# A streaming encoder step on 8 cores: float32 operands in place of 16-bit halves for the products with 72 moving columns

## The chip, the cores and the metric

The kernel runs on the 8 cores of one Trainium2 chip, all with the same program and each with its own tokens. No core exchanges anything with another. The metric is the time on the device of the slowest core, in microseconds. Three runs of the kernel before took 523.78 to 525.74 us, median 524.43.

## The reference

One layer of a trunk for two groups of tokens: a prompt of 512 tokens and a decode group of 64, D = 1024, with a memory of 256 tokens. All is float32.

```python
h = rmsnorm(x, norm_mix_pre)
u, q, k, v, g_s, g_a = split(h @ w_in)           # 1024, 1024, 256, 256, 1024, 1024
y = ssm(u)                                        # 64 groups x 16 channels, 64 complex states each
y = gelu(y + ssm_d * u);  y = y * sigmoid(y @ w_glu)
att = band_attention(q, k, v)                     # own chunk of 64 and two chunks before, ALiBi, sinks
mixed = sigmoid(g_s) * (y @ p_ssm) + sigmoid(g_a) * (att @ p_att)
x = x + rmsnorm(mixed @ w_out)
mk, mv = rmsnorm(mem) @ w_xk, rmsnorm(mem) @ w_xv
x = x + rmsnorm(cross_attention(rmsnorm(x) @ w_xq, mk, mv) @ w_xo)
x = x + rmsnorm(relu(rmsnorm(x) @ w_ff1) ** 2 @ w_ff2)
```

The outputs are x for every token, the window's keys and values, the last states of the recurrence and the memory's keys and values.

## The kernel before

**Tokens.** A core owns 64 prompt tokens and 8 decode tokens, the 72 columns (`OWN`) of all products of its own. For the states and keys that come from earlier tokens it also projects four tiles of 128 tokens to U, and some of them to K and V. For those and for the memory's K and V the token tiles are the wide operand.

**Weights.** All weights are cut into 164 slabs of 128 x 1024 float32 (512 KB), used once each, in the order of `ORDER`: U 8, V 2, K 2, Q 8, GS 8, GA 8, PATT 8, GLU 8, PSSM 8, OUT 8, MK 8, XQ 8, MV 8, XO 8, FF1 32, FF2 32. SyncE issues their loads in that order into a ring of 12 buffers, to which the stages that end add more (`MORE`). A load into a used buffer waits until TensorE has done with the slab in it (`slab_done`). The tokens, tables, stores and the memory's tiles are issued on the same queue in between.

**Splitting.** Each weight is used as two 16-bit parts. The high part is the upper half of the float32 as it lies there, read as bf16. For the low part VectorE (`lows`, L780) or GpSimd (`lows`, L400) subtracts the high part from the weight and writes the rest as f16 over the lower half, 128 x 1024 elements per slab. `ON_POOL` says which engine does which slab: 88 slabs go to VectorE, 76 to GpSimd. VectorE's are placed by hand between its other work. GpSimd does its own as they land, between its other tasks.

**Products of 72 columns.** `tile` (L1164 to L1175) makes one output of 128 features x 72 tokens from one slab: for each of 8 blocks of 128 rows, a load of 128x128 weights and a matmul of 72 columns for each pair of parts. Three pairs are used where the moving operand is f16 high and low (`four=False`: Q, GS, GA, XQ, FF1), four where it is bf16 high and f16 low (PATT, GLU, PSSM, OUT, XO, FF2). So the moving operand is split too: ScalarE copies it to the high part (oH, attH, yH, ygH, mixH, xH, xaH, fH), and VectorE subtracts to the low part (attL, yL, ygL, mixL, xL, xaL, fL), and TensorE waits for the low part. oH and oL are ScalarE's copies of hH and hL. The bank of a tile is one of three; ScalarE or VectorE empties it (`emptied`).

**Order.** The program of each engine is written out by hand:

1. U for five token tiles, the tables of the recurrence (powers on GpSimd), then on VectorE the recurrence over 64 steps: per step two products (L889) and four additions (L895) on 32 elements each. 50 steps come first, with subtractions for V, K and Q between them, while TensorE does V, K, Q and the attention scores (L1315).
2. VectorE takes the row maxima (L911 to L917). Then come 16 rounds of two pairs: TensorE turns a table (L1343), ScalarE copies it, TensorE multiplies it with U (L1357), VectorE multiplies and sums (L952, L942) and does one of the last recurrence steps. At the end of each of the first 12 rounds TensorE makes one gate tile (`gate_tile`).
3. Probabilities turned and multiplied with V (L1371 to L1396), the last two gate tiles, PATT 0 to 3, the state products for y (L1420, L1422), PATT 4 to 7, GLU, PSSM, OUT.
4. MK with the first norm's sums in between, XQ, scores over memory, MV, values (L1506), XO.
5. The norm chain (`sub_layer`: L1073 to L1113 on VectorE, sums over partitions with L1449 on TensorE, roots on ScalarE), FF1 with relu and square, FF2, the last norm, the store.

Of the kernel before, what the change touches and what calls it, by code (L numbers as in the profile page):

```python
# [62 lines left out]
for t_ in range(NSLAB):  # L63
    if t_ in MORE:
# [66 lines left out]
def build(nc, a):  # L131
    ctx = ExitStack()
    with ctx:
# [46 lines left out]
        ga, attH, attL, oH, oL, O_END = row(  # L180
            o, ("gate_a", full), ("attH", full, BF16), ("attL", full, F16), ("oH", full, F16), ("oL", full, F16))
# [30 lines left out]
        sq2, o2, xH, xL, xq, psc, o = row(SUB0, ("sq2", full), ("o2", full), ("xH", full, F16), ("xL", full, F16), ("xq", full),  # L212
                                          ("psc", [P, 3, NMEM]))
# [3 lines left out]
        yd, y, yH, yL, yg, ygH, ygL, mix, MIX_END = row(  # L217
            U0, ("yd", full), ("y", full), ("yH", full, BF16), ("yL", full, F16), ("yg", full), ("ygH", full, BF16),
            ("ygL", full, F16), ("mix", full))
        mixH, mixL, xaH, xaL, px0, px1, px2, o = row(  # L220
            MIX_END, ("mixH", full, BF16), ("mixL", full, F16), ("xaH", full, BF16),
            ("xaL", full, F16), ("px0", [P, 2, P]), ("px1", [P, 2, P]), ("px2", [P, 2, P]))
# [4 lines left out]
        fH, fL, f0, f1, *relu, tsum, _ = row(B0, ("fH", [P, FF // P, OWN], BF16), ("fL", [P, FF // P, OWN], F16), ("f0", [P, OWN]), ("f1", [P, OWN]),  # L227
                                          *[(f"relu{i}", [P, OWN]) for i in range(RELUS)], ("tsum", [P, 2, OWN]))
# [14 lines left out]
        f = [f0, f1]  # L243
        ps = ctx.enter_context(nc.psum_tensor("ps", [P, 8, 512], F32))

        def sem(name):
# [11 lines left out]
        (const_ready, sum_ready, o_ready, sq_ready, ss_ps, root_ready, h_full, h_high, h_low, u_ps, u_cp, dt_ready, angle_ready, trig_ready, tabs_clear, c_part_ready,  # L258
         bbar_ready, c_ready, b_ready, bt_ps, bt_cp, ut_ps, ut_cp, bu_ps, bu_cp, p_ready, turn_ps, turn_cp, m_ps, m_read, m_sum, own_done, smp_done,
         ch_ready, hp_ready, inject_ready, y_ps) = map(sem, (  # L260
             "const_ready", "sum_ready", "o_ready", "sq_ready", "ss_ps", "root_ready", "h_full", "h_high", "h_low", "u_ps", "u_cp", "dt_ready",
             "angle_ready", "trig_ready", "tabs_clear", "c_part_ready", "bbar_ready", "c_ready", "b_ready", "bt_ps", "bt_cp", "ut_ps", "ut_cp", "bu_ps", "bu_cp",
             "p_ready", "turn_ps", "turn_cp", "m_ps", "m_read", "m_sum", "own_done", "smp_done", "ch_ready", "hp_ready", "inject_ready", "y_ps"))
        (v_cp, gates_ready, den_ready, qs_ready, sc_ps, negm_ready, exp_ready, esink_ready, prob_ready, pt_ps, pt_cp, pv_ps, pv_cp, atth_ready, att_ready,
         yd_ready, gelu_ready, yh_ready, yl_ready, yg_ready, ygh_ready, ygl_ready, mix_ready, mixh_ready, mixl_ready, mv_cp, xs_ps, xm_ready,
         xe_ready, xp_ready, xt_ps, xt_cp, xv_ps, xah_ready, xal_ready, f_ready, fh_ready, fl_ready,
         part_ready, total_ps, total_root, sub_ready, hf_ready, hh_ready, hl_ready, out_ready, y_done, sq2_ready) = map(sem, (
             "v_cp", "gates_ready", "den_ready", "qs_ready", "sc_ps", "negm_ready", "exp_ready", "esink_ready", "prob_ready", "pt_ps", "pt_cp", "pv_ps", "pv_cp",
             "atth_ready", "att_ready", "yd_ready", "gelu_ready", "yh_ready", "yl_ready", "yg_ready", "ygh_ready", "ygl_ready",
             "mix_ready", "mixh_ready", "mixl_ready", "mv_cp", "xs_ps", "xm_ready", "xe_ready", "xp_ready", "xt_ps", "xt_cp", "xv_ps",  # L270
             "xah_ready", "xal_ready", "f_ready", "fh_ready", "fl_ready", "part_ready", "total_ps",
             "total_root", "sub_ready", "hf_ready", "hh_ready", "hl_ready", "out_ready", "y_done", "sq2_ready"))
# [41 lines left out]
        def _(sp):  # L314
# [5 lines left out]
            def tokens(n):  # L320
                if n >= 2:
                    sp.wait_ge(h_low, n - 1)
                src = a["x_own"] if n == OWN_T else a["x_tiles"][n - 1]
                sp.dma_start(x_stage[n % 2][:, :, 0:COLS[n]], src).then_inc(x_loaded[n], 16)
# [25 lines left out]
            for t in range(RING, NSLAB):  # L350
# [22 lines left out]
                if t == SLAB["XQ", 0] - 1:  # L373
                    sp.wait_ge(slab_done, SLAB["PSSM", 7] + 1)
                    sp.wait_ge(mixl_ready, 8)
                    sp.wait_ge(stored, 16 * 5)
# [100 lines left out]
        def _(act):  # L477
# [5 lines left out]
            def norm_squares(n):  # L483
# [4 lines left out]
                s_.activation(sq[:, :, 0:c], x_stage[n % 2][:, :, 0:c], ACT.Square).then_inc(sq_ready, 1)  # L488
# [7 lines left out]
            def norm_high(n):  # L496
                act.wait_ge(h_full, n + 1)
                copy(h_of(hH, n), x_stage[n % 2][:, :, 0:COLS[n]]).then_inc(h_high, 1)
# [154 lines left out]
            for dst in (attH, q):  # L653
                copy(dst[:, :, 0:CH], ps[:, 3, :].rearrange("p (i t) -> p i t", i=8))
                last = copy(dst[:, :, CH:OWN], ps[:, 7, 256:256 + 64].rearrange("p (i t) -> p i t", i=8))
            last.then_inc(atth_ready, 1)
# [8 lines left out]
            act.wait_ge(gelu_ready, 1)  # L665
            copy(yH[:], y[:]).then_inc(yh_ready, 1)
# [995 lines left out]
```

## Time and profile before

| | |
|---|---|
| median of three runs | 524.43 us |
| profiled execution, slowest core (core 2), first to last instruction | 519.3 us |
| what lies around that span, against the median | 5.1 us |
| spans of the eight cores | 511.5 to 519.3 us |
| TensorE busy (matmuls / weight loads) | 72% / 56% |
| VectorE, GpSimd, ScalarE busy | 80%, 57%, 26% |
| subtractions on VectorE / GpSimd | 88, 125.7 us / 76, 204.2 us |
| read from memory | 94.20 MB |

The profile gives spans and no total of its own for the profiled execution, so its own time is taken as the span, and 5.1 us stand between it and the median. PE is TensorE's matmuls and PEld its weight loads, DVE VectorE, ACT ScalarE, POOL GpSimd. A busy share is an average over stages with different limits, and a matmul's record is longer than the distance to the next, because they are pipelined; distances are read from starts or from counts in a stretch. The granted clock is given as a share of 2.4 GHz; it is 1.0 or 0.5 (1.2 GHz) at any moment.

### The profile page before, as it was taken

The page shows a single profiled execution, that of the slowest core. Times are in us where ns is not written, and L with a number is a line of the kernel's source. Part 1 is how long each engine was busy: PE and PEld are TensorE (multiplying, and loading weights), DVE is VectorE, ACT ScalarE, POOL GpSimd, SP SyncE. Part 2 cuts the span into 40 slices and gives each one's busy share as a digit, 9 for nine tenths or more (in the row PEclk, how much of TensorE's full clock was granted, in tenths as well). Part 3 has the DMA queues.
Part 4 walks back from the last instruction along what each step waited for, and adds up shares of the span by engine and source line. Part 5 has one row for each costly group of instructions (what it writes and reads, how often), then busy time and mean ns, then how long its engine had stood idle before and what let it go on. Part 6 is the DMA issues. An engine that isn't in the chain of part 4 may idle for free.

```text
span 519.3 us, 12912 instructions; the slowest of 8 cores (511.5 to 519.3 us)
## 1 busy us (share of the span) xinstructions
PE 371.4 (72%) x5462; PEld 292.2 (56%) x5462; DVE 417.0 (80%) x873; ACT 133.4 (26%) x354; POOL 297.6 (57%) x194
## 2 busy tenths in 40 slices
PE   0676959381971688399999657599998736774995
PEld 0333544130661566276899657589546726764995
DVE  4786298999999949999865789969690788999982
ACT  4135841210010255133302303212302233341000
POOL 3499999955167301924432453756696634534990
PEclk9989879877795869788699887889998958799898
DMA  7970100066182527230266999996999999999100
GB/s 190 318 249 2 41 1 0 0 194 208 42 254 112 160 69 210 92 124 1 79 210 232 289 326 339 337 308 241 274 309 347 258 329 333 325 319 351 68 5 24
DMA packets 28601, 98.28 MB, mean 189 GB/s; under 512 B 4480, under 2 KB 5376, under 8 KB 28032
## 3 DMA queue, kind: packets, MB, share of 16 engines
q1 hardware_dynamic: 28544, 97.47, 58.2%
q8 instruction: 43, 0.70, 0.5%
q14 instruction: 14, 0.11, 0.1%
HBM read 94.20 MB, written 3.25 MB: 188 GB/s over the span
## 4 chain that ended last, share of the span: by engine, by line
DVE 48%; PE 36%; issue 7%; ACT 4%; DMA 3%; SPq 1%; DVEq 0%; ACTq 0%
PE ps L1173 19%; DVE own_s L895 12%; DVE raw L780 9%; DVE pp_own L889 6%; DVE x_stage L790 5%; PE ps L1493 4%; DMA raw<-in_slabs 3%; PE ps L1420 2%; DVE mb L952 2%; DVE fL L1141 2%; DVE r_b L942 2%; PE ps L1506 2%; DVE mem_x L790 2%; PE ps L1263 1%; DVE rroot L788 1%
## 5 line engine op out<-in xcount | busy, mean ns | idle before, releaser
L400 POOL TENSOR_TENSOR raw<-raw 128x1024 f16<-128x1024 f32 x76 | 204.2, 2699 | 163.2 <-DMA raw<-in_slabs 163.2
L780 DVE TENSOR_TENSOR raw<-raw 128x1024 f16<-128x1024 f32 x88 | 125.7, 1484 | 2.1 <-DMA raw<-in_slabs 2.1
L1218 PE MATMUL ps<-raw,hH 128*128 128x512 f16 (+3 forms) x160 | 56.0, 417 | 20.4 <-DVE hL L808 20.3
L895 DVE TENSOR_TENSOR own_s<-own_s,pp_own 128x32 f32<-128x32 f32 x252 | 69.6, 331 | 0.0
L1173 PE MATMUL ps<-xH,raw 128*128 128x72 f16 x640 | 36.1, 207 | 14.0 <-issue 9.1
L1173 PEld LDWEIGHTS ps<-xH,raw 128*128 128x128 bf16 (+1 forms) x640 | 35.5, 106 | 11.1 <-issue 6.0
L1218 PEld LDWEIGHTS ps<-raw,hH 128*128 128x128 f16 (+1 forms) x160 | 17.1, 107 | 43.9 <-DVE hL L808 21.5
L1173 PE MATMUL ps<-fH,raw 128*128 128x72 bf16 x512 | 35.8, 203 | 4.8 <-DVE raw L780 2.9
L1173 PE MATMUL ps<-xL,raw 128*128 128x72 f16 x320 | 35.8, 207 | 2.7 <-issue 2.7
L1173 PEld LDWEIGHTS ps<-fH,raw 128*128 128x128 bf16 (+1 forms) x512 | 35.4, 102 | 3.3 <-issue 3.3
L889 DVE TENSOR_TENSOR pp_own<-a_step,own_s 128x64 f32<-128x64 f32 x126 | 35.6, 324 | 1.7 <-ACT own_s L481 1.7
L1173 PEld LDWEIGHTS ps<-xL,raw 128*128 128x128 bf16 x320 | 33.2, 106 | 6.3 <-issue 6.2
L1173 PEld LDWEIGHTS ps<-fL,raw 128*128 128x128 bf16 (+1 forms) x512 | 35.4, 103 | 1.9 <-issue 1.9
L1173 PE MATMUL ps<-oH,raw 128*128 128x72 f16 x384 | 25.6, 213 | 15.0 <-DVE raw L780 15.0
L1173 PE MATMUL ps<-fL,raw 128*128 128x72 f16 x512 | 35.8, 203 | 0.0
L1218 PE MATMUL ps<-raw,hL 128*128 128x512 bf16 (+1 forms) x80 | 33.3, 416 | 0.0
L1173 PEld LDWEIGHTS ps<-oH,raw 128*128 128x128 bf16 (+1 forms) x384 | 23.4, 109 | 16.8 <-issue 15.8
L790 DVE SCALAR_TENSOR_TENSOR x_stage<-x_stage,vecs,rroot 128x128 f32<-128x128 f32 (+1 forms) x40 | 28.3, 776 | 0.2
L1357 PE MATMUL ps<-u_tok,turned 128*64 128x80 f32 x256 | 18.2, 270 | 12.2 <-DVE mb L952 9.2
L1173 PE MATMUL ps<-mmH,raw 128*128 128x256 f16 x128 | 23.9, 291 | 3.8 <-DVE raw L780 3.8
L1173 PE MATMUL ps<-oL,raw 128*128 128x72 f16 x192 | 24.3, 213 | 0.0
L1357 PEld LDWEIGHTS ps<-u_tok,turned 128*64 128x64 f32 x256 | 12.8, 156 | 19.0 <-issue 13.9
(282 smaller groups left out, 957.4 us busy)
## 6 DMA issues: line engine op xcount, KB each, us to landing
raw<-in_slabs SPq DMA_DIRECT2D x164, 512.0 KB, 11.7
x_stage<-in_x_tiles SPq DMA_DIRECT2D x4, 512.0 KB, 6.8
mem_x<-in_mem_tiles SPq DMA_DIRECT2D x2, 512.0 KB, 4.7
smk<-in_mem_k SPq DMA_DIRECT2D x1, 1024.0 KB, 14.1
smv<-in_mem_v SPq DMA_DIRECT2D x1, 1024.0 KB, 16.3
out_mem_k_new<-mkT SPq DMA_DIRECT2D x1, 1024.0 KB, 4.5
out_mem_v_new<-mv SPq DMA_DIRECT2D x1, 1024.0 KB, 8.2
bias<-in_bias SPq DMA_DIRECT2D x1, 864.0 KB, 4.4
```

The source lines that it names most:

```text
L400: g.tensor_tensor(low(t), raw[SLOT[t]][:], high(t), ALU.subtract).then_inc(low_pool, 1)
L780: v.tensor_tensor(low(t), raw[SLOT[t]][:], high(t), ALU.subtract).then_inc(low_dve, 1)
L790: last = v.scalar_tensor_tensor(x[:, k, 0:c], x[:, k, 0:c], vecs[:, gain, k:k + 1], rroot[:, 0:c], ALU.mult, ALU.mult)
L889: chain.mark(v.tensor_tensor(pp_own[:, :, :, r], a_step[:, :, :, r], own_s[:, t - 1, :, r].unsqueeze(1).broadcast_to([P, 2, 2, PAIRS // 2] ...
L895: chain.mark(v.tensor_tensor(own_s[:, t, :, r], own_s[:, t, :, r], by, ALU.add))
L942: last = v.tensor_reduce(r_b[:, c, 2 * o2_:2 * o2_ + 2].rearrange("p j c i -> p j (c i)"), mb[o2_ % 2][c][:], AX.X, ALU.add)
L952: last = v.tensor_tensor(mb[o2_ % 2][c][:], sums, b2, ALU.mult)
L1141: v.tensor_tensor(fL[:, j], f[j % 2][:], fH[:, j], ALU.subtract).then_inc(fl_ready, 1)
L1173: last = mm(out, w[:, c], x[:, k0 + k], start=(start and k == 0 and p == 0), stop=(stop and k == KT - 1 and p == len(parts) - 1))
L1218: last = mm(out[:, half], x[:, k], w[:, c], start=(k == 0 and p == 0), stop=(k == KT - 1 and p == 2))
L1357: last = mm(ps[64 * gi:64 * gi + 64, 6 + r // 2 % 2, o_:o_ + SLOTS * 16], turned[r % 3][:, c, 64 * gi:64 * gi + 64], u_tok[:, :, ch], star ...
L1493: last = mm(ps[:, 2 * m + half, :], x[:, k, m * P:(m + 1) * P], w[:, c], start=(k == 0 and p == 0), stop=(k == KT - 1 and p == 2))
```

## The change

- `SPLIT` names the slabs that stay split: U, V, K, MK, MV (28 of 164). `ON_POOL` puts the odd ones of U, MK and MV on GpSimd, all others on VectorE. The other 136 slabs are not touched by VectorE or GpSimd; TensorE waits for their load alone.
- `tile` takes one pair for those slabs: the slab as float32 and one float32 moving operand.
- All high and low parts of moving operands with 72 columns go, with their copies and subtractions. The products read q (holding the attention's result), y, yg, mix, xh, xa and f, all float32. For Q, GS and GA it is the normalized token tile itself, which gets a buffer of its own (`h_own`). Its hH and hL stay for U, V and K.
- `tokens` for the third tile no longer waits for the first tile's low part. The wait before the last added buffers is on `mix_ready`.
- On ScalarE, `mem_high(0)` and `mem_squares(1)` come right behind `mem_root(0)`.
- f is kept whole (32 x 72) in place of two buffers and its halves.

```diff
-ON_POOL = [name in ("GS", "GA") or name == "PATT" and j not in (4, 6) or
-           name not in ("V", "K", "PATT") and (t % 3 == 1 if t >= SLAB["XQ", 0] else t % 2 == 1) for t, (name, j) in enumerate(SLAB_LIST)]
-LOW_COUNT = [sum(ON_POOL[i] == ON_POOL[t] for i in range(t + 1)) for t in range(NSLAB)]
+SPLIT = [name in ("U", "V", "K", "MK", "MV") for name, _ in SLAB_LIST]
+ON_POOL = [SPLIT[t] and name in ("U", "MK", "MV") and j % 2 == 1 for t, (name, j) in enumerate(SLAB_LIST)]
+LOW_COUNT = [sum(SPLIT[i] and ON_POOL[i] == ON_POOL[t] for i in range(t + 1)) for t in range(NSLAB)]
...
+        def stage(n):
+            return h_own if n == OWN_T else x_stage[(n - 1) % 2]
...
             def tokens(n):
-                if n >= 2:
+                if n >= 3:
                     sp.wait_ge(h_low, n - 1)
...
-            act.wait_ge(h_low, 1)
-            copy(oH[:], h_of(hH, OWN_T))
-            copy(oL[:], h_of(hL, OWN_T)).then_inc(o_ready, 1)
...
             mem_root(0)
-            for j in range(8):
-                act.wait_ge(mix_ready, j + 1)
-                copy(mixH[:, j], mix[:, j]).then_inc(mixh_ready, 1)
-                if j == 3:
-                    mem_high(0)
-                    mem_squares(1)
+            mem_high(0)
+            mem_squares(1)
...
                 tile_out(("FF1", j), relu[j % RELUS][:], ACT.Relu)
-                act.wait_ge(*emptied(TILE["FF1", j]))
-                s_.activation(fH[:, j], relu[j % RELUS][:], ACT.Square).then_inc(fh_ready, 1)
...
             for j in range(32):
                 dve.wait_ge(*emptied(TILE["FF1", j]))
-                if j >= 2:
-                    dve.wait_ge(fl_ready, j - 1)
-                v.tensor_tensor(f[j % 2][:], relu[j % RELUS][:], relu[j % RELUS][:], ALU.mult).then_inc(f_ready, 1)
-                lows(SLAB["FF1", 20] + j // 2, 1)
-                if j:
-                    hidden_low(j - 1)
+                v.tensor_tensor(f[:, j], relu[j % RELUS][:], relu[j % RELUS][:], ALU.mult).then_inc(f_ready, 1)
...
             def slab_ready(t):
-                pe.wait_ge(low_pool if ON_POOL[t] else low_dve, LOW_COUNT[t])
-
-            def tile(n, t, xh, xl, four, cols=OWN, k0=0, start=True, stop=True):
+                if SPLIT[t]:
+                    pe.wait_ge(low_pool if ON_POOL[t] else low_dve, LOW_COUNT[t])
+                else:
+                    pe.wait_ge(w_loaded[SLOT[t]], 16 * USES[t])
+
+            def tile(n, t, x, x_low=None, cols=OWN, k0=0, start=True, stop=True):
 
                 slab_ready(t)
-                hi, lo = high(t), low(t)
                 out = bank(n, cols)
+                parts = [(high(t), x), (high(t), x_low), (low(t), x)] if SPLIT[t] else [(raw[SLOT[t]], x)]
                 for k in range(KT):
                     c = slice(k * P, (k + 1) * P)
-                    parts = [(hi, xh), (hi, xl), (lo, xh)] + ([(lo, xl)] if four else [])
-                    for p, (w, x) in enumerate(parts):
-                        last = mm(out, w[:, c], x[:, k0 + k], start=(start and k == 0 and p == 0),
+                    for p, (w, x_) in enumerate(parts):
+                        last = mm(out, w[:, c], x_[:, k0 + k], start=(start and k == 0 and p == 0),
                                   stop=(stop and k == KT - 1 and p == len(parts) - 1))
                 last.then_inc(slab_done, 1)
```

## Rows read from the trace of the kernel before

**Rows 1.** The page's picture: busy tenths, granted clock and GB/s in 40 slices.

```profile
PE   0676959381971688399999657599998736774995
PEclk9989879877795869788699887889998958799898
GB/s 190 318 249 2 41 1 0 0 194 208 42 254 112 160 69 210 92 124 1 79 210 232 289 326 339 337 308 241 274 309 347 258 329 333 325 319 351 68 5 24
```

**Rows 2.** The page's chain that ended last, by engine.

```profile
DVE 48%; PE 36%; issue 7%; ACT 4%; DMA 3%; SPq 1%; DVEq 0%; ACTq 0%
```

**Rows 3.** L1173 alone, core 2: stretch, length, busy (count), clock, DMA share, GB/s.

```profile
484.00:512.00 28.00, 28.00 (x855) 0.99 0.02 4
```

**Rows 4.** Timeline, PEld and PE at 346.4 us: start, length, instruction, count.

```profile
346.45 0.53 PEld L1449 LDWEIGHTS ps<-tsum,ones 128*128 128x128 f32 x4
346.55 0.56 PE L1449 MATMUL ps<-tsum,ones 128*128 128x72 f32 x4
```

**Rows 5.** Timeline, TensorE at 47.4 us.

```profile
47.42 0.42 PE L1251 MATMUL ps<-ident,u_own 72*128 72x72 f32 x4
```

**Rows 6.** Timeline, TensorE, 396 to 399 us.

```profile
396.53 1.06 PE L1506 MATMUL ps<-px,smv 128*128 128x128 f32 x4
398.23 1.06 PE L1506 MATMUL ps<-px,smv 128*128 128x128 f32 x4
```

**Rows 7.** Stretches of TensorE: core 2 at 244 us, core 5 at 162 us.

```profile
244.00:250.00 6.00, 6.00 (x29) 0.50 0.00 0
162.00:172.00 10.00, 10.00 (x55) 0.50 0.23 81
```

**Rows 8.** Timeline, VectorE, 128 to 183 us.

```profile
128.98 0.35 DVE L889 TENSOR_TENSOR pp_own<-a_step,own_s 128x64 f32<-128x64 f32 x2
129.70 1.28 DVE L780 TENSOR_TENSOR raw<-raw 128x1024 f16<-128x1024 f32 x1
...
156.42 7.45 DVE L895 TENSOR_TENSOR own_s<-own_s,pp_own 128x32 f32<-128x32 f32 x4
...
177.34 1.76 DVE L911 SCALAR_TENSOR_TENSOR scores<-ps,bias 128x1536 f32<-128x1536 f32 x1
...
182.63 0.17 DVE L917 TENSOR_SCALAR negm<-mx 128x9 f32<-128x9 f32 x1
```

**Rows 9.** Stretch of V and K on TensorE.

```profile
131.10:146.80 15.70, 15.67 (x121) 0.82 0.29 92
```

**Rows 10.** The chain in order of time, 184 to 192 us.

```profile
185.03 0.81 PE ps L1357 x8
...
187.20 1.55 PE ps L1173 x24
...
189.23 0.74 PE ps L1357 x8
```

**Rows 11.** Stretches of TensorE, core 2.

```profile
236.10:253.50 17.40, 17.09 (x98) 0.68 0.00 1
253.50:260.60 7.10, 7.07 (x177) 0.82 0.47 152
260.60:277.60 17.00, 16.18 (x258) 1.00 0.67 218
277.60:336.10 58.50, 39.78 (x929) 0.87 0.96 312
360.40:366.90 6.50, 6.46 (x194) 1.00 0.76 228
405.60:417.50 11.90, 9.09 (x257) 0.96 0.93 276
430.30:512.50 82.20, 65.62 (x1793) 0.90 0.64 212
```

**Rows 12.** Timeline, VectorE, 424 to 430 us.

```profile
424.56 1.91 DVE L780 TENSOR_TENSOR raw<-raw 128x1024 f16<-128x1024 f32 x1
427.94 2.29 DVE L1113 TENSOR_TENSOR xL<-xq,xH 128x288 f16<-128x288 f32 x2
```

More of the change, by code:

```diff
@@ L497, in norm_high @@
                 act.wait_ge(h_full, n + 1)
-                copy(h_of(hH, n), x_stage[n % 2][:, :, 0:COLS[n]]).then_inc(h_high, 1)
+                copy(h_of(hH, n), stage(n)[:, :, 0:COLS[n]]).then_inc(h_high, 1)
             def norm(n):
@@ L652, in _ @@
             act.wait_ge(pv_ps, 9)
[L653 to L656, printed above, removed]
+            copy(q[:, :, 0:CH], ps[:, 3, :].rearrange("p (i t) -> p i t", i=8))
+            copy(q[:, :, CH:OWN], ps[:, 7, 256:256 + 64].rearrange("p (i t) -> p i t", i=8)).then_inc(atth_ready, 1)
             for i in range(GATES_LAST, len(GATES)):
@@ L755, in _ @@
                 for cols, src in mixed_values(h):
-                    last = copy(xaH[:, 2 * h:2 * h + 2, cols], src)
+                    last = copy(xa[:, 2 * h:2 * h + 2, cols], src)
                 last.then_inc(xah_ready, 1)
@@ L771, in _ @@
             v = nc.vector
-            todo = [t for t in range(NSLAB) if not ON_POOL[t]]
+            todo = [t for t in range(NSLAB) if SPLIT[t] and not ON_POOL[t]]
             def lows(until, most=1000):
@@ L1185, in tiles @@
                         pe.wait_ge(*emptied(n - 3))
-                    tile(n, SLAB[name, j], xh, xl, four, cols)
+                    tile(n, SLAB[name, j], x, x_low, cols)
             def squares(n, src, cols):
@@ L1407, in _ @@
                 gate_tile(i)
-            tiles("PATT", 0, PATT_FIRST, attH, attL, True, ready=(att_ready, 1))
+            tiles("PATT", 0, PATT_FIRST, q, ready=(atth_ready, 1))
             pe.wait_ge(own_done, 1)
@@ L1433, in _ @@
                     squares(5, msq, P)
-                    pe.wait_ge(ygl_ready, 8)
-                tiles("PSSM", j, j + 1, ygH, ygL, True)
+                    pe.wait_ge(yg_ready, 8)
+                tiles("PSSM", j, j + 1, yg)
             def mem_keys(j0, j1):
-                tiles("MK", j0, j1, mmH, mmL, False, cols=NMEM)
+                tiles("MK", j0, j1, mmH, mmL, cols=NMEM)
             squares(6, msq, P)
-            tiles("OUT", 0, 8, mixH, mixL, True, ready=(mixl_ready, 8))
+            tiles("OUT", 0, 8, mix, ready=(mix_ready, 8))
             def total(n):
@@ L1457, in _ @@
             mem_keys(6, 8)
-            tiles("XQ", 0, 8, xH, xL, False, ready=(hl_ready, 2))
+            tiles("XQ", 0, 8, xh, ready=(hf_ready, 2))
             for j in (5, 6, 7):
@@ L1508, in _ @@
                     last.then_inc(xv_ps, 1)
-            tiles("XO", 0, 8, xaH, xaL, True, ready=(xal_ready, 1), free=(mv_cp, 2))
+            tiles("XO", 0, 8, xa, ready=(xah_ready, 4), free=(mv_cp, 2))
             total(2)
             total(3)
-            tiles("FF1", 0, 32, xH, xL, False, ready=(hl_ready, 4))
+            tiles("FF1", 0, 32, xh, ready=(hf_ready, 4))
             for j in range(8):
@@ L1517, in _ @@
                     if j == 0:
-                        pe.wait_ge(fl_ready, 8 * s + 8)
-                    tile(n, SLAB["FF2", 4 * j + s], fH, fL, True, k0=8 * s, start=(s == 0), stop=(s == 3))
+                        pe.wait_ge(f_ready, 8 * s + 8)
+                    tile(n, SLAB["FF2", 4 * j + s], f, k0=8 * s, start=(s == 0), stop=(s == 3))
             total(4)
```

122 lines of the change are left out of this document (30 added, 92 removed).

## The prediction

> **What bounds the kernel now.** I read the 40-slice picture first, then the shares of the chain, then single intervals. The picture [rows 1] shows the bytes coming late: hardly any traffic between a tenth and a quarter of the span, some 310 to 340 GB/s from just over half of it almost to the end. TensorE is full only in parts, and its clock sags wherever it has waited. The chain [rows 2] is half VectorE (the recurrence at L895 and L889, the low halves at L780) and a third TensorE. So three things take turns: VectorE up to about 236 us, then slabs arriving at about 1.57 us each (0.524 MB at 334 GB/s) with the subtraction behind them, then TensorE alone for the last slabs. The change takes load from VectorE, GpSimd and ScalarE, and puts TensorE on another kind of product. So everything turns on the price of that product.
>
> **The price of a float32 product with 72 columns.** 136 slabs change kind: 64 that took three 16-bit products per k (Q, GS, GA, XQ, FF1) and 72 that took four. A 16-bit product starts every 33 ns at 2.4 GHz: 28.0 us hold 855 of them [rows 3]. So a slab costs 24 or 32 times 33 ns, 0.79 or 1.06 us. At 1.2 GHz 24 of them take 1.55 us from the first start to the last end [rows 10], a good 0.1 of it the last one's tail: 60 ns each, 1.44 us.
>
> The kernel has one product of the new form, the sum over partitions at L1449 (128x128 float32 weights, 72 columns). Two of its calls show as four records on each side, so one float32 product is two loads and two matmuls. The four loads run from 346.45 over 0.53 us [rows 4]; a load alone takes about 0.19, so they start 0.111 us apart ((0.53-0.19)/3). The matmuls could go faster: the transposes at L1251, 72 columns too, put four in 0.42 us [rows 5], at 0.23 for one some 64 ns apart. They are one record each and so a different form; I take them as the low end. The high end of the same form is L1506: in its 1.2 GHz part eight records lie between the starts at 396.53 and 398.23, 0.213 us each [rows 6]. I take 0.111 us per record at 2.4 GHz, since L1449 is the form itself and the load, which 72 columns don't shorten, sets it; and 0.213 us at 1.2 GHz. A slab is 8 products, 16 records: **1.79 us at 2.4 GHz, 3.42 us at 1.2 GHz**. The first is already slower than the slabs arrive, the second twice so. The subtraction that is saved was 1.3 to 1.4 us on another engine.
>
> A page rule speaks for a smaller price. The Trainium skill, "FP8 and Floating Point Precision" on true FP32, counts four passes, and "TensorE: Matmul & The Clock Gate", section "Back-to-back issue gap", gives N/2.4 + 2.5 ns for one; as an estimate from these pages four passes of 72 are 130 ns a product and 1.04 us a slab. L1449 shows 222 ns [rows 4], so I do not follow it; the rival below on the faster side is its case.
>
> **Which clock?** This decides the size. Three stretches bear on it. At 396 to 399 us float32 products of 128 columns ran back to back at 1.2 GHz, and from 399.5 the same ones show 2.4. But on core 2 from 244 to 250 us, float32 products of 64 columns kept TensorE busy for 6.00 of 6.00 us at a granted 0.50, and on core 5 the scores (L1315) filled 10.00 of 10.00 us at 0.50 [rows 7]. Both ended at 1.2 GHz. The new tiles lie nearest to the 64-column row: 72 columns, half of the time spent under the load. So I expect: once the clock has fallen ahead of a run of float32 tiles, it stays down through that run however busy the engine is; where the run begins at 2.4 GHz without pauses, it holds. The doubt is that half of those products use 64 rows and the new ones 128.
>
> The Trainium skill says the opposite. "TensorE: Matmul & The Clock Gate", section "Why this matters for your kernels", advises to keep TensorE busy continuously to reach the full clock. By that rule the long last stretch would come back to 2.4 GHz; that is the first rival.
>
> **The sum, stage by stage**, on core 2's profiled span of 519.3 us. The median of the runs is 524.43, 5.1 more; I add that at the end.
>
> *To the start of the rounds.* From 116 us VectorE runs 33 steps, each 0.72 us where nothing is beside it (128.98 to 129.70), and eight subtractions of 1.3 us; GpSimd's subtractions hold it up, as in the 7.45 us at 156.42 [rows 8]. With four subtractions (V, K) and none on GpSimd, 33 x 0.72 + 4 x 1.3 = 29 us, ended at 146. TensorE becomes the late one: V's low half is ready at 124 instead of 131, V and K take 15.7 us (131.1 to 146.8) [rows 9], Q 8 x 1.79 = 14.3, so 154 (124 + 15.7 + 14.3); scores 6.5 more; then VectorE's softmax head (177.34 to 182.8) without GpSimd beside it, some 4.5: 165. **-17.5 us.**
>
> *The 16 rounds.* TensorE has run out two tiles earlier and waits for the maxima and ScalarE's table, so the clock falls as before. A round at 1.2 GHz is 4.20 us (185.03 to 189.23) with a gate tile of 1.44 in it [rows 10]; with 3.42 it is 6.2. Twelve of these and four of 2.8 are 86 us against 51.2 (185 to 236.1): **+35**. If the clock held, a round would be some 3.3, and this term -1.5. In between come the probabilities: 17.4 us at a mean clock of 0.68 [rows 11], all at 1.2 GHz now: **+3**.
>
> *GA6 to PATT3.* Six tiles, 7.1 us before [rows 11], directly behind the 64-column products: 6 x 3.42 = 20.5. **+13.5** (+3.6 at 2.4 GHz). Then the state products (L1420, L1422), 17.0 us at 2.4 GHz [rows 11], start at the low clock. They are dense; I take two thirds of a clock step, **+3** (from 0 to +17 if they all run doubled).
>
> *PATT4 to OUT.* 28 slabs, 58.5 us before [rows 11], mostly waiting for bytes and subtractions. Now 28 x 1.79 = 50.1, squares and joints 5: **-3.5**. The low-half waits at every joint go, and what is late next is TensorE itself. XQ: 14.3 against 6.4, **+7.9**. XO: 14.3 against 11.9, **+2.4** [rows 11]. MK, MV and the attention over memory stay as they are.
>
> *XO to FF1.* Before, 12.8 us from the last XO product (417.5) to 430.3, in them two subtractions (the one at 424.56 took 1.91, partly under a wait) and the 2.29 us of xL [rows 12]. Those go: **-3.5**, and 9.3 us of almost idle TensorE are left.
>
> *FF1 and FF2.* 64 slabs, begun after that idle time and so at 1.2 GHz, and by the row of 244 to 250 left there: 64 x 3.42 = 218.6 against 82.2 [rows 11]. **+136.4**.
>
> Sum: -17.5 + 35 + 3 + 13.5 + 3 - 3.5 + 7.9 + 2.4 - 3.5 + 136.4 = +176.7; span 696, time **701 us**.
>
> What I cost at nothing: the removed copies on ScalarE (it is 26% busy) and the moved squares and copy of the second memory tile, which the 14 us of PSSM and OUT cover; exposed they would be 2 us. The token loads that go out one wait earlier have idle queues around them, and VectorE's scaling sets when they are used. The low halves of MV, now four on VectorE and four on GpSimd, lie under XQ's 14 us; uncovered, 1.3 us each. The stores and memory loads on the same queue have slack, since TensorE takes 1.79 us or more per slab. ScalarE and VectorE need 0.23 us each for a hidden tile.
>
> **Rivals.**
> *Clock comes back in the long run.* For: the rule above, and 399.5 us. Against: rows 7. If it returns in FF only, FF is 64 x 1.79 + 3 = 118 and the time 600. If it also holds in the rounds and in GA6 to PATT3, the terms are -17.5 - 1.5 + 0 + 3.6 + 0 - 3.5 + 7.9 + 2.4 - 3.5 + 35.4 = +23: 547.
> *Clock stays down after the state products too.* L1420 reads its columns with a wide stride; if that read slows in step with the clock, the stretch thins out and may not bring the clock back. Then +11 there and between 12 and 28 slabs more at 3.42: +31 to +57, some 750.
> *Faster.* If loads hide behind matmuls as in L1251, a record is 64 ns, a slab 1.03 us, below the 1.57 of its bytes, and the relief elsewhere counts: -17.5, -7 in the rounds (GpSimd's seven subtractions no longer stop VectorE there), -6 in PATT4 to OUT, -3.5, -12 in FF, +1.4 in XQ: about 480. Linear between 480 at 60 ns and 547 at 111, it is faster than now if a record stays below about 95 ns and the clock holds at 2.4 GHz. Against: rows 4 is the same form and shows 111.
>
> **Chances.** Forecast (low clock in FF, back after the state products) 0.62; low clock through OUT 0.14; back in FF only 0.09; full clock nearly throughout 0.09; faster 0.03; the rest, costs that cancel, 0.03. A time of 590 to 765 holds the first three but for their edges, about 0.8. About 0.5% (2.6 us) is what a measurement can tell from no change. Faster 0.03, within it 0.01, slower 0.96.
>
> **What would show it.** L1173 with 16 records per slab 0.11 apart at 2.4 GHz and 0.21 at 1.2; the clock row at 5 through the last 218 us with TensorE at 9; 12 subtractions on VectorE besides U's; none on GpSimd between 113 and 230 us; the maxima (L917) near 165 us; steps 0.72 apart. The forecast is wrong if FF shows 2.4 GHz, or if records at L1173 come 64 ns apart.

## The result and the profile after

Four runs of the changed kernel took 684.17 to 687.10 us, median 685.78; four of the kernel before, on the same chip, 521.86 to 525.74, median 524.11. The ratio is 1.307 (95% interval 1.300 to 1.314): slower by 162 us. Executions in which one die showed a lower clock than the other are left out of all figures below; that takes 14 of the 25 of the kernels with 128 columns ahead of MK, so some of these have few left.

The profiled execution took 685.46 us; its slowest core, core 0, spans 683.5 us, so 2.0 us lie around the span. In the changed kernel L1097 is the product of `tile`, L1280 and L1266 the products and turns of the rounds, L1343 and L1345 the state products, L1371 the sum over partitions, L750 and L393 the subtractions of VectorE and GpSimd. First the page of core 0: the picture in 40 slices (PE, PEclk and GB/s as in [rows 1]), the chain by engine ([rows 2]), and of the groups those of the new products and of what is left of the subtractions (count, then busy us and mean ns of one, then the idle time before).

```profile
PE   1877747897999999999999998959999999999996
...
PEclk9999888997555555599999999975555555555555
...
GB/s 238 327 12 31 1 0 247 152 249 90 93 93 67 88 32 0 143 136 278 325 342 321 310 316 255 253 322 222 153 154 154 153 154 1 0 1 1 0 1 17
...
PE 78%; DVE 13%; ACT 4%; DMA 2%; issue 2%; SPq 1%; DVEq 0%; ACTq 0%
...
L1097 PE MATMUL ps<-xh,raw 128*128 128x72 f32 x640 | 123.9, 392 | 1.9 <-DVE xh L1055 1.9
L1097 PEld LDWEIGHTS ps<-xh,raw 128*128 128x128 f32 x640 | 123.7, 305 | 2.1 <-DVE xh L1055 2.1
L1097 PE MATMUL ps<-f,raw 128*128 128x72 f32 x512 | 109.4, 421 | 0.0
L1097 PEld LDWEIGHTS ps<-f,raw 128*128 128x128 f32 x512 | 109.3, 333 | 0.0
...
L393 POOL TENSOR_TENSOR raw<-raw 128x1024 f16<-128x1024 f32 x12 | 24.5, 2045 | 125.2 <-DMA raw<-in_slabs 125.2
...
L750 DVE TENSOR_TENSOR raw<-raw 128x1024 f16<-128x1024 f32 x16 | 26.0, 1648 | 1.3 <-DMA raw<-in_slabs 1.3
```

The bound has moved: of the chain, TensorE had 36% and VectorE 48%; now 78% and 13%. Two stretches stand at 5 in the clock's row, and PE is at 9 in nearly all of both. A clock that is low while the engine is full makes most of the loss, as the experiments show. The bytes come at over 300 GB/s mainly in the middle, and there too TensorE is at 9. In the last stretch they come at 153 to 154, one slab for each 3.42 us that TensorE spends on one, and then not at all, since all slabs are in.

The same stage by stage, as in [rows 11]: length of the stretch, busy us and count of PE, PEld, DVE, ACT and POOL, granted clock, DMA share, GB/s.

```profile
164.80:248.90 84.10, 83.30 (x509) 68.06 (x509) 36.34 (x144) 19.45 (x62) 4.82 (x2) 0.50 0.24 76
248.90:269.80 20.90, 20.90 (x100) 13.93 (x99) 13.12 (x28) 3.83 (x17) 6.20 (x6) 0.50 0.00 1
269.80:290.50 20.70, 20.70 (x98) 20.57 (x98) 3.27 (x7) 3.14 (x6) 0.00 (x0) 0.50 0.40 118
290.90:306.70 15.80, 15.80 (x255) 15.70 (x253) 1.85 (x10) 0.00 (x0) 0.00 (x0) 0.95 0.35 142
306.70:328.30 21.60, 21.60 (x194) 21.60 (x194) 3.46 (x15) 4.53 (x10) 0.00 (x0) 1.00 0.93 270
384.30:398.40 14.10, 14.04 (x126) 13.89 (x125) 0.60 (x1) 1.86 (x9) 2.31 (x1) 1.00 0.97 326
434.10:448.70 14.60, 14.51 (x130) 14.51 (x130) 1.44 (x2) 2.22 (x9) 0.00 (x0) 1.00 0.89 249
448.80:457.80 9.00, 1.81 (x8) 1.29 (x6) 6.04 (x14) 3.23 (x7) 0.00 (x0) 0.73 1.01 332
457.80:676.60 218.80, 218.79 (x1026) 218.79 (x1026) 8.90 (x34) 9.60 (x41) 0.00 (x0) 0.50 0.24 83
```

These are the 16 rounds, the turned probabilities, GA6 to PATT3, the state products, PATT4 to the first norm's sums of GLU, XQ, XO, the gap behind XO, and FF1 with FF2. In the chain in order of time (start, length), PATT4 to 7 with GLU and then FF are one piece each:

```profile
306.73 21.59 PE ps L1097 x192
...
457.81 218.74 PE ps L1097 x1024
```

That is 0.112 us a record in the first and 0.2136 in the second. It is the same instruction with the same tile, at 2.4 GHz and at 1.2.

Each stage beside the prediction, both in us of the span against before (starts from the chains of waits in order of time):

| stage | before | after | moved | forecast |
|---|---|---|---|---|
| to the first product of the rounds | 185.0 | 164.8 | -20.2 | -17.5 |
| 16 rounds | 51.1 | 84.1 | +33.0 | +35 |
| probabilities | 17.4 | 20.9 | +3.5 | +3 |
| GA6 to PATT3 | 7.1 | 21.0 | +13.9 | +13.5 |
| state products | 17.0 | 15.8 | -1.2 | +3 |
| PATT4 to the start of MK | 58.5 | 55.4 | -3.1 | -3.5 |
| MK | 19.2 | 16.7 | -2.5 | 0 |
| XQ | 12.0 | 20.0 | +8.0 | +7.9 |
| attention over memory | 38.2 | 35.3 | -2.9 | 0 |
| XO | 11.9 | 14.5 | +2.6 | +2.4 |
| XO to FF1 | 12.8 | 9.1 | -3.7 | -3.5 |
| FF1, FF2 | 82.2 | 218.7 | +136.5 | +136.4 |

(XQ's two numbers start at the end of MK's first two blocks, 355.4 and 378.9, so they hold the last of MK's products too.) The rows sum to +163.9, against 683.5 - 519.3 = 164.2. All of this is core 0. One row differs much between cores: the probabilities take 20.9 us here and 13.2 to 18.8 on the other seven, where the clock was back for part of them; on core 0 it was 0.50 from the rounds to PATT3.

### The profile page after: what moved, and what is told of

Read it like the earlier page. It is cut to its first block, busy times and chain, and to the rows that moved or that the text cites. A ratio compares the mean times of both kernels' runs of the same rounds, so it can differ in the third digit from the quotient of the medians.

```text
span 683.5 us, 9257 instructions; the slowest of 8 cores (674.4 to 683.5 us)
## 1 busy us (share of the span) xinstructions
PE 614.9 (90%) x3790; PEld 534.0 (78%) x3798; DVE 237.9 (35%) x739; ACT 118.1 (17%) x297; POOL 118.1 (17%) x130
## 4 chain that ended last, share of the span: by engine, by line
PE 78%; DVE 13%; ACT 4%; DMA 2%; issue 2%; SPq 1%; DVEq 0%; ACTq 0%
PE ps L1097 58%; DVE x_stage L760 4%; PE ps L1280 3%; PE ps L1415 3%; DVE own_s L865 3%; DMA raw<-in_slabs 2%; PE ps L1266 2%; PE ps L1343 2%; DVE pp_own L859 2%; PE ps L1223 1%; PE ps L1428 1%; PE ps L1308 1%; PE ps L1309 1%; PE ps L1187 1%; DVE raw L750 1%
## 5 line engine op out<-in xcount | busy, mean ns | idle before, releaser
L1097 PE MATMUL ps<-xh,raw 128*128 128x72 f32 x640 | 123.9, 392 | 1.9 <-DVE xh L1055 1.9
L1097 PEld LDWEIGHTS ps<-xh,raw 128*128 128x128 f32 x640 | 123.7, 305 | 2.1 <-DVE xh L1055 2.1
L1097 PE MATMUL ps<-f,raw 128*128 128x72 f32 x512 | 109.4, 421 | 0.0
L1097 PEld LDWEIGHTS ps<-f,raw 128*128 128x128 f32 x512 | 109.3, 333 | 0.0
L1097 PE MATMUL ps<-h_own,raw 128*128 128x72 f32 x384 | 69.6, 362 | 0.0
L1097 PEld LDWEIGHTS ps<-h_own,raw 128*128 128x128 f32 x384 | 66.8, 273 | 2.2 <-issue 2.0
L393 POOL TENSOR_TENSOR raw<-raw 128x1024 f16<-128x1024 f32 x12 | 24.5, 2045 | 125.2 <-DMA raw<-in_slabs 125.2
L865 DVE TENSOR_TENSOR own_s<-own_s,pp_own 128x32 f32<-128x32 f32 x252 | 42.1, 222 | 0.0
L1280 PEld LDWEIGHTS ps<-u_tok,turned 128*64 128x64 f32 x256 | 18.2, 219 | 13.7 <-issue 9.6
L1280 PE MATMUL ps<-u_tok,turned 128*64 128x80 f32 x256 | 25.7, 354 | 3.5 <-ACT turned L474 3.5
L750 DVE TENSOR_TENSOR raw<-raw 128x1024 f16<-128x1024 f32 x16 | 26.0, 1648 | 1.3 <-DMA raw<-in_slabs 1.3
L760 DVE SCALAR_TENSOR_TENSOR x_stage<-x_stage,vecs,rroot 128x128 f32<-128x128 f32 x32 | 24.2, 824 | 0.1
L1097 PE MATMUL ps<-mmH,raw 128*128 128x256 f16 x128 | 21.4, 273 | 1.7 <-DVE raw L750 1.7
```

The lines of the kernel that those rows point to most:

```text
L393: g.tensor_tensor(low(t), raw[SLOT[t]][:], high(t), ALU.subtract).then_inc(low_pool, 1)
L750: v.tensor_tensor(low(t), raw[SLOT[t]][:], high(t), ALU.subtract).then_inc(low_dve, 1)
L760: last = v.scalar_tensor_tensor(x[:, k, 0:c], x[:, k, 0:c], vecs[:, gain, k:k + 1], rroot[:, 0:c], ALU.mult, ALU.mult)
L865: chain.mark(v.tensor_tensor(own_s[:, t, :, r], own_s[:, t, :, r], by, ALU.add))
L1097: last = mm(out, w[:, c], x_[:, k0 + k], start=(start and k == 0 and p == 0), stop=(stop and k == KT - 1 and p == len(parts) - 1))
L1280: last = mm(ps[64 * gi:64 * gi + 64, 6 + r // 2 % 2, o_:o_ + SLOTS * 16], turned[r % 3][:, c, 64 * gi:64 * gi + 64], u_tok[:, :, ch], star ...
```

## The experiments

Two theories stood against each other at first. **A:** the weight load sets the distance between float32 records, 72 columns fill only part of it, and a run of such products that begins at 1.2 GHz stays there. **B:** the low clock is a property of long float32 runs, or of this chip's load, and no arrangement of the columns or of the work ahead brings it back.

**1. TensorE kept busy in the gap ahead of FF1.** 66 products without use, 16-bit and 256 columns wide, stand in the gap behind XO; FF1 and FF2 are untouched.

```diff
             total(2)
+            keep_busy(40)
             total(3)
+            keep_busy(26)
             tiles("FF1", 0, 32, xh, ready=(hf_ready, 4))
```

> The changed kernel with 66 16-bit matmuls of 256 columns added on TensorE, which nothing reads: 40 behind the first sum and 26 behind the second sum of the norm chain ahead of FF1, to fill its idle time. Theory (the clock fell in that idle time, and float32 tiles of 72 columns neither lower nor raise it): FF1 begins at 2.4 GHz and holds it, 64 slabs take 64 x 1.79 = 115 us in place of 218.7, and the time is 585 us (580 to 592). Rival (float32 tiles of 72 columns let the clock fall from wherever they begin): FF is 1.2 GHz again after a few us, and the time is 686 to 690.

Measured: 582.18 us (579.59 to 582.94, the kernel before 524.94 beside it), ratio 1.108 (1.101 to 1.115). Core 1, all of FF in one stretch (columns as above):

```profile
456.60:571.00 114.40, 114.40 (x1027) 114.40 (x1025) 8.92 (x34) 9.57 (x41) 0.00 (x0) 1.00 0.49 153
```

The same 1024 records take 114.3 us instead of 218.7, with nothing changed in them but the clock at which they begin. So the stage's +136.4 is two terms: +32 for the float32 product itself (114.3 against 82.2) and +104.4 for the gap ahead of it. B falls. The rounds of this kernel, whose surroundings were left as they were, still take 6.15 us each.

**2. 128 moving columns in FF1 and FF2.** Seven of eight products of a slab read 128 neighbouring columns and add into 128 columns of the same bank; the eighth reads and adds to the 72 alone. The first 72 sums are the real ones; those in the other 56 have no meaning and are not read.

```diff
+WIDE = ('FF1', 'FF2')
...
+                        more_ = wide and k < KT - 1
+                        o_ = bank(n, P) if more_ else out
+                        v_ = flat[:, (k0 + k) * OWN:(k0 + k) * OWN + P] if more_ else x_[:, k0 + k]
+                        last = mm(o_, w[:, c], v_, start=(start and k == 0 and p == 0),
```

> The changed kernel with 128 moving columns in place of 72 for 7 of 8 products of each FF1 and FF2 slab; the 56 more columns are the next block's, go to columns of the bank that nothing reads, and the result is the same. Theory (at either clock the weight load sets the interval, 0.111 and 0.213 us a record, and more columns per load bring the clock back): FF starts at 1.2 GHz, rises within some us and takes about 118 us; time 588 us (582 to 595). Rival 1 (the interval is set by the moving columns): 128/72 of the cost, FF 218.7 x 1.78 = 389 at 1.2 GHz, time 850, or above 650 at 2.4. Rival 2 (float32 products keep the clock down whatever their width): 686.

Measured: 583.24 us (581.38 to 584.29), ratio 1.110 (1.104 to 1.117). All of FF on core 7 (columns as in the first table of stretches):

```profile
455.40:572.80 117.40, 117.34 (x1026) 117.30 (x1026) 8.93 (x35) 9.61 (x41) 0.00 (x0) 0.98 0.50 154
```

Then TensorE in L1103 alone between 470 and 560 us (core 7), then the same stretch of experiment 1 (L1097, core 1), then 200 us of the changed kernel's FF (L1097, core 0); columns: PE, PEld, clock, DMA share, GB/s.

```profile
470.00:560.00 90.00, 90.00 (x808) 90.00 (x808) 1.00 0.51 153
```
```profile
470.00:560.00 90.00, 90.00 (x808) 90.00 (x808) 1.00 0.47 146
```
```profile
470.00:670.00 200.00, 200.00 (x940) 200.00 (x939) 0.50 0.22 74
```

808 records in 90 us with 128 columns and 808 with 72: 0.111 us each, to the record. The 56 more columns cost nothing, so it is not the columns that set the distance. That the 128x128 float32 load does, the same in both, is the explanation left; no experiment here changed the load alone. And with 128 columns the clock comes back by itself behind the same idle gap (0.98 over the whole of FF), where with 72 a TensorE busy for 200.00 of 200.00 us is held at 0.50.

**3. 128 columns in all float32 tiles.**

```diff
+WIDE = ('Q', 'GS', 'GA', 'PATT', 'GLU', 'PSSM', 'OUT', 'XQ', 'XO', 'FF1', 'FF2')
```

> As before, with 128 moving columns in all float32 tiles (Q, GS, GA, PATT, GLU, PSSM, OUT, XQ, XO, FF1, FF2). Theory: also the 16 rounds come back to 2.4 GHz, a round with a gate tile takes 3.3 to 3.6 us in place of 6.15 (-33 us), GA6 to PATT3 some 12 in place of 20.7 (-9); with FF as in the narrower one 543 us (535 to 555). Rival (in the rounds the waits for ScalarE keep the clock low whatever the tile): only FF gains, 585.

Measured: 541.75 and 544.86 us, ratio 1.035 (1.027 to 1.043). In the chain of core 0, two gate tiles in a row, GA6 to PATT3, and FF:

```profile
204.75 1.93 PE ps L1103 x16
208.14 1.94 PE ps L1103 x16
...
235.94 13.13 PE ps L1103 x96
...
416.05 117.19 PE ps L1103 x1024
```

A round, 6.15 us in the changed kernel, takes 3.4 once the clock is back, and the six tiles of GA6 to PATT3 13.1 us instead of 20.7. What stays is the price of the float32 product itself: 117.19 us for FF against 82.2, and 1.79 us for a slab of XQ.

**4. One part alone: Q.** In the kernel before, Q's eight slabs are used as float32 from a normalized tile with a buffer of its own; all other slabs stay split.

```diff
+PLAIN = ('Q',)
+SPLIT = [name not in PLAIN for name, _ in SLAB_LIST]
...
-            tiles("Q", 0, 1, oH, oL, False, free=(v_cp, 2))
-            tiles("Q", 1, 8, oH, oL, False)
+            tiles("Q", 0, 1, h_own, None, False, free=(v_cp, 2))
+            tiles("Q", 1, 8, h_own, None, False)
```

> The kernel before with only Q (8 slabs) taken as float32 from the normalized tile; all other slabs and operands stay split. Theory (in the front, VectorE was late; four subtractions on it and four on GpSimd that stopped it go, while Q's 14.3 us on TensorE lie where it waited): the row maxima come 8 to 14 us earlier, and this carries to the end: 513 us (509 to 517). Rival (slabs arriving at 1.57 us each from 280 us on set the end, and what is won in front is waited for there): 520 to 525.

Measured: 511.47 us (510.62 to 517.17), ratio 0.976 (0.970 to 0.984): faster, though the interval leaves open whether by more than 2%. The row maxima's last step lies at 170.8 us instead of 182.6 ([rows 8]), 11.8 earlier, and the span of the slowest core ends 10.6 earlier (508.7). Here VectorE is the late one, and eight subtractions that go are worth more than the 1.0 us (1.79 against 0.79) that TensorE pays for each slab.

**5. Everything up to OUT but the gates.** Q, PATT, GLU, PSSM and OUT as float32, GS, GA and all from MK on as before; once with 128 columns, once with 72. The pair was timed a second time, on another chip.

```diff
+PLAIN = ('Q', 'PATT', 'GLU', 'PSSM', 'OUT')
+WIDE = ('Q', 'PATT', 'GLU', 'PSSM', 'OUT')     # or ()
...
-            tiles("PATT", PATT_FIRST, 8, attH, attL, True)
-            pe.wait_ge(yl_ready, 1)
+            tiles("PATT", PATT_FIRST, 8, q, None, True)
+            pe.wait_ge(gelu_ready, 1)
```

> The kernel before with Q, PATT, GLU, PSSM and OUT as float32, each product but the last of a slab with 128 moving columns (56 of them thrown away); GS, GA, XQ, XO, FF1 and FF2 stay split. Theory (a record costs 0.111 us whatever its columns, and the removed subtractions matter only where VectorE or GpSimd were late): Q alone brought 13.5 us; four PATT tiles ahead of the state products cost 4 x (1.79 - 1.06) = 2.9 more, the 28 slabs of PATT4 to OUT save 3.5, and the newly bare wait for the second memory tile costs up to 3.5: 511.5 + 2.9 - 3.5 + 0 to 3.5 = 511 to 514. Rival (the subtractions in that stage cost more than I read, since they also delayed the slabs' arrival): below 508. Rival (the clock falls ahead of PATT and stays down): above 525.

> The same five groups of slabs as float32, but with 72 moving columns everywhere. Theory (a run of 72-column float32 tiles that begins at 1.2 GHz stays there, one that begins at 2.4 GHz holds it): ahead of PATT0 stand GA6 and GA7 in 16-bit products, at full clock, so nothing differs from the run with 128 columns: within 2 us of it. Rival (the narrow tiles lose the clock by themselves, even where they begin at 2.4): 4 x 1.63 = 6.5 us more in PATT0 to PATT3 and up to 28 x 1.63 = 46 more behind the state products.

> The kernel with Q, PATT, GLU, PSSM and OUT as float32 and 128 moving columns, timed again beside the one with 72. Theory: only PATT0 to PATT3, behind the low clock of the turned probabilities, tell them apart, 11.0 us against 16.7 in the two profiles so far, so this one is 4 to 6 us faster than the one with 72 columns: 499 to 501, and 0.955 of the kernel before. Rival (the difference is chance): the two agree within 2 us.

> The same with 72 moving columns: 505 as before, 0.965 of the kernel before; rival: equal to the one with 128 columns.

Measured: with 72 columns 504.92 us (ratio 0.968, 0.960 to 0.976) and in the second pair 504.72 (0.965, 0.962 to 0.968). With 128 columns the first pair has one execution, 501.92 us, and the second five, 499.88 to 505.93 (median 500.59; 0.959, 0.955 to 0.963). Both are below my 511 to 514: the first rival was right. The 72-column kernel's first profile (core 1, 502.6) is 6.1 us shorter than experiment 4's (core 7, 508.7). The rounds and the probabilities together give 7.2 of this (62.8 against 70.0), the stretch from the state products to MK 5.3 (70.2 against 75.5), and GA6 to PATT3 takes 9.2 back (16.8 against 7.6); the rest lies ahead of the rounds (0.9) and behind the start of MK (some 1.9). I had priced the relief of TensorE's own stage and forgotten who else had done PATT's subtractions: GpSimd, beside VectorE's work in the rounds. The recorded prediction had this price, 7 us in the rounds, but only in its rival "faster". From the rounds to GA6 GpSimd's busy time falls from 29.67 to 16.53 us, and VectorE's from 62.92 to 55.61 at nearly equal work (168 and 172 instructions). Experiment 4 first (its stretch begins 0.9 us ahead of the rounds), then the 72-column kernel:

```profile
172.30:243.20 70.90, 60.02 (x703) 43.77 (x704) 62.92 (x168) 23.98 (x83) 29.67 (x18) 0.74 0.30 90
```
```profile
172.30:235.10 62.80, 56.10 (x703) 41.15 (x703) 55.61 (x172) 23.00 (x79) 16.53 (x11) 0.83 0.35 102
```

My theory of the clock was wrong about the place. I had written that GA6 and GA7, 16-bit here, run at full clock ahead of PATT. In fact they begin at 1.2 GHz, behind the probabilities, and the clock may or may not return on them. The chain has GA6, GA7 and PATT0 to PATT3 as one piece, 48 products in 16-bit halves and 64 float32 records (start, length): cores 2, 3 and 4 of the second 72-column kernel, one line each.

```profile
230.60 16.71 PE ps L1159 x112
...
234.80 16.71 PE ps L1159 x112
...
234.93 10.97 PE ps L1159 x112
```

Over the 16 cores of its two profiles the piece takes 9.98 to 11.03 us on twelve and exactly 16.71 on four. 48 x 0.060 + 64 x 0.213 = 16.5 is the low clock to the end, 48 x 0.060 + 64 x 0.111 = 10.0 a return at the first float32 record, and each record before the return adds 0.102. So on the twelve the clock came back on GA6 and GA7 or within the first ten float32 records behind them, on the four never, and nothing lies between 11.03 and 16.71. My rule needs this amendment: a narrow run entered at 1.2 GHz just behind 16-bit products can still come up in its first ten records; none came up later, in 16 of these runs or on any of the eight cores in the changed kernel's FF. Where the gates are narrow float32 too, as in the changed kernel, GA6 to PATT3 never came up (20.45 to 20.68 us on all eight cores). With 128 columns all 16 cores of the two profiles take 10.0 to 11.5 us. The medians of the second pair lie 4.1 us apart, where my expectation was 4 to 6. That the four slow pieces make this difference is likely and not shown: the two kernels' times overlap (499.88 to 505.93 against 502.48 to 507.48), and in the second 72-column profile the slowest core (4, 500.7 us) is one whose clock had come back.

**6. The end put back.** Q, GS, GA, PATT, GLU, PSSM and OUT as in the changed kernel, XQ, XO, FF1 and FF2 split as before.

```diff
+PLAIN = ('Q', 'GS', 'GA', 'PATT', 'GLU', 'PSSM', 'OUT')
+WIDE = ()
...
-                tiles(name, j, j + 1, oH, oL, False)
+                tiles(name, j, j + 1, h_own, None, False)
```

> The changed kernel with XQ, XO, FF1 and FF2 put back to split 16-bit operands (Q, GS, GA, PATT, GLU, PSSM, OUT stay float32 with 72 columns). Theory: the terms of the sum for these groups are taken off 685.8: 136.4 (FF), 7.9 (XQ), 2.4 (XO), and 3.5 come back in the gap behind XO: 542.6, so all that the change costs outside them is some 18 us. Rival (the stages are not independent: the relief up to OUT lets FF's slabs come earlier, or their subtractions are now late): off by more than 8 us.

Measured: 543.67 us (542.28 to 545.29), against 542.6 from the terms; ratio to the kernel before 1.040 (1.036 to 1.044). The stages add up: of the loss of 162 us, 142 is XQ, XO and FF with the gap ahead of it, and 20 the rest. The stretch of the rounds (167 to 251 us, core 2) and the six tiles (from 270.20) are the changed kernel's:

```profile
167.00:251.00 84.00, 83.20 (x504) 67.94 (x500) 37.99 (x149) 19.05 (x62) 4.81 (x2) 0.50 0.24 76
270.20:290.90 20.70, 20.70 (x97) 20.57 (x98) 3.27 (x7) 3.14 (x6) 0.00 (x0) 0.50 0.47 141
```

**7. The same with 128 columns.**

```diff
-WIDE = ()
+WIDE = ('Q', 'GS', 'GA', 'PATT', 'GLU', 'PSSM', 'OUT')
```

> The same as the run with XQ, XO, FF1 and FF2 put back, but with 128 moving columns in the float32 tiles. Theory (128 columns cost nothing per record and the clock comes back): rounds of 3.4 us instead of 6.15 after the first few, six tiles at 13 instead of 20.7, so from the all-wide kernel's 541.8 less 35.0 (FF), 7.9 (XQ), 2.4 (XO) plus 3.5 = 500. Rival (the rounds' gain is eaten since the slabs of PATT to OUT can't come faster than 1.57 us each): some 510. Rival (the clock stays down in the rounds): 530.

Measured: 501.45, 504.21 and 504.75 us, ratio 0.963 (0.958 to 0.969). Against experiment 6 that is 39 us less, for 56 columns that nobody reads. In the chain a gate tile and the round around it (core 5):

```profile
176.31 1.94 PE ps L1159 x16
178.25 0.22 PE ps L1329 x2
178.46 0.43 PE ps L1343 x8
178.90 0.37 PE ps L1329 x2
179.27 0.00 issue
179.27 0.50 PE ps L1343 x8
179.78 1.94 PE ps L1159 x16
```

From one gate tile to the next 3.47 us, where the changed kernel takes 6.15 (3.62 of it the tile). So the low clock in the rounds was the narrow tile's doing, and not that of the rounds' own products beside it (L1343, 128x64 weights and 80 moving columns), which are unchanged here and run at 2.4 GHz. The changed kernel shows the same on seven of its eight cores: there the clock is back at the end of the four last rounds, which have no gate tile (245.3 to 251.5 us). The turned probabilities behind the rounds still fall to 1.2 GHz, in this kernel as before it ([rows 7]); core 5, columns as in the first table of stretches:

```profile
224.00:230.00 6.00, 6.00 (x29) 3.83 (x28) 5.79 (x12) 0.93 (x5) 5.02 (x5) 0.50 0.00 0
```

The L1343 rows also bear on what sets the distance: eight records take 0.43 us to the next piece, 0.054 each, although 80 columns move, and their loads are half as wide. They lie in two halves of the array (`tile_position`), so this is a hint for the load and no proof.

The three kernels of experiments 5 and 7 are all faster than the kernel before. The one with float32 up to OUT except the gates and 128 columns has the lowest median: 500.59 us, against 523.31 for the kernel before beside it. Its interval (0.955 to 0.963) overlaps that of experiment 7 (0.958 to 0.969), so which of the two is faster is open.

## Why the prediction was right, and where it was not

Forecast: 701 us, range 590 to 765; measured 685.78.

**The price of the record** held. L1449 gave 0.111 us at 2.4 GHz and L1506 0.213 at 1.2; measured 0.112 and 0.2136. That the load sets it was argued from two rows; experiment 2 now shows that the columns do not. The rival "faster", in which a record hides its load and takes 64 ns, occurred in no float32 tile of 72 columns. Against 130 ns a product, the prediction's estimate from the Trainium skill ("FP8 and Floating Point Precision", "TensorE Precision Notes", and "TensorE: Matmul & The Clock Gate", "Back-to-back issue gap"), stand 223 ns measured: a product shows as two records. The Trainium skill's section on the gap says of N/2.4 + 2.5 that it leaves out the weight load and comes out low for few columns, and the trace agrees.

**The clock in FF** held, +136.5 against +136.4, and with the reason given for it: begun behind a gap, at 1.2 GHz, and kept there. The rule that was weighed against it was "keep TensorE busy" (the Trainium skill, "TensorE: Matmul & The Clock Gate", section "Why this matters for your kernels"). The trace does not agree for the narrow products: busy for 218.79 of 218.80 us at a granted 0.50. It agrees for the products with 128 columns (0.98 over FF). In times, the wider products bring 102 us in FF alone and 142 in all tiles against the changed kernel, and 39 against experiment 6.

**The rounds and GA6 to PATT3** held within 2 and 0.4 us. The tile takes 3.42 us plus a tail, and a round 6.15 against 6.2; the four rounds without a tile took 2.4 and not 2.8. The six tiles took 20.68 us on core 0, forecast 20.5. The other half of the prediction's clock rule, that a run begun at 2.4 GHz without pauses holds it, is too simple. On cores 2, 4 and 7 GA6 began at 2.4 GHz, right behind the probabilities, and the clock fell 0.2 to 0.3 us into it and stayed down (core 2: the piece, then just before it and in it):

```profile
262.72 20.46 PE ps L1097 x96
```
```profile
262.00:262.70 0.70, 0.70 (x8) 0.58 (x7) 0.69 (x2) 0.00 (x0) 0.00 (x0) 1.00 0.00 0
263.00:286.70 23.70, 23.70 (x147) 23.57 (x147) 4.76 (x15) 2.89 (x6) 0.00 (x0) 0.50 0.51 190
```

FF in experiment 1 and PATT4 to OUT in the changed kernel did keep 2.4 GHz; the 16-bit products and the state products stood close ahead of them.

**The probabilities** met their term (+3.5 against +3) by luck. The forecast had them all at 1.2 GHz; that is so on core 0, which was the slowest, and on no other, as said under the table.

**Steps that were off**, all to the same side and 15.4 us in sum:

- *The front*, -20.2 instead of -17.5. I took V's low half as ready at 124 us; it was at 121.4. Q's last product ended at 150.7 (forecast 154), the maxima at 161.3 (forecast 165). 1.3 us of the gain were lost again: ScalarE was in two copies (c_part) when the maxima came, and loaded its table only at 162.59; before, it did so at once (182.87).
- *The state products*, -1.2 instead of +3. I had priced two thirds of a clock step for a start at 1.2 GHz. They are dense, and the clock was back almost at once (mean 0.95). The kernel before had also waited some 0.9 us in this stretch (16.18 us busy of 17.0, [rows 11]); that wait is gone.
- *MK* (-2.5) and *the attention over memory* (-2.9), both costed at nothing. I had put the wait at this joint down as part of PATT4 to OUT and not asked at what clock MK begins behind it. Before, TensorE had paused within OUT, and stood idle for 3.79 us behind it, until the second memory tile was normalized and the low halves were there (336.14); MK began at 1.2 GHz. Now OUT runs without pauses, the same chain is late by 1.69 us of idle TensorE, and MK begins at 2.4 GHz. The chain of waits of the changed kernel:

```profile
350.32 0.96 DVE rroot L758
...
351.31 5.48 DVE mem_x L760 x8
...
359.12 2.91 DVE raw L750
362.04 0.14 issue
362.17 8.02 PE ps L1097 x72
```

 Of the kernel before, the same first piece of MK in the chain (10.57 against 8.02 us), and its stretch with clock 0.75:

```profile
336.14 10.57 PE ps L1173 x72
```
```profile
336.10:346.70 10.60, 10.56 (x74) 8.41 (x75) 7.11 (x7) 0.77 (x2) 7.18 (x3) 0.75 0.97 306
```

 That mean of PATT4 to MK came out near its term (-3.1 against -3.5) with another content: 53.7 us of products and sums without a pause, and 1.7 of waiting that I had not listed. In the attention over memory it is the values' products (L1506, now L1428) that no longer meet a clock drop on core 0: 64 records take 7.40 us against 9.03. They took 9.02 and 9.03 on cores 1 and 6 of the changed kernel, and 7.40 on cores 4 and 6 of the kernel before, so these 1.6 us vary from core to core in either kernel. Why a drop comes there on some cores and not on others stays open.
- *Around the span* lie 2.0 us and not 5.1: the median of other runs less the span of one profile is not that distance. The kernel before too shows 1.8 to 2.1 us between an execution's time and its slowest core's span, so the profile behind the 519.3 us was of an execution some 3 us below the median. This made 3.1 of the 15.5 us by which the forecast lay above the profiled execution.

**The range** held, and the chance of 0.62 stood on the case that came. The misses behind the 15.5 us have one sign and did not cancel; that FF came within 0.1 us of its term is closer than its two rows could promise. The rival with the low clock through OUT (750) fell with the state products: the wide-stride read did not thin them out. The two rivals in which the clock comes back (600 and 547) are what experiments 2 and 3 make by hand, at 583 and 542: their condition was absent here, and their sums were off by 17 and 5 us, most of it the same steps as above.

## What to carry to other kernels

Where operands are split to spare TensorE, count what the splitting costs each engine stage by stage: here it was worth dropping up to OUT, where VectorE was late, and not behind it, where FF's float32 records alone take 114 us and the whole stage had taken 82; dropped everywhere it cost 162 us, dropped up to OUT except in the gates, with the columns widened, it gained 22. Before giving TensorE a form that runs for long, look for the same form in the trace at both levels of the clock, and for what stands just ahead of the run: a gap there cost 104 us in a stage of 114. A product whose distance does not hang on its columns can be widened: here 128 columns took no longer than 72, and that alone brought the clock back.

## What the hardware showed that I had not expected

- 128 moving columns cost exactly what 72 cost in a float32 product with 128x128 weights: 808 records in 90 us for both.
- For the narrow form the low clock behaves like a latch: a run of 72-column float32 products that began at 1.2 GHz came up within its first ten records or, through 1024 of them, not at all. The same program did the one on twelve cores and the other on four.
- The witness for a low clock under full load ([rows 7]) was right about the outcome, but the rounds needed another: there the narrow gate tiles held the clock down, and with 128 columns in them the rounds' own products run at 2.4 GHz. The products of rows 7 themselves fall to 1.2 GHz with either width of the tiles.
